# Attention and feed-forward buffers moved to 128-byte boundaries of their partition

## The chip, the cores and the metric

The kernel runs on one core of one Trainium2 chip. The metric is device time in microseconds; a kernel's time is the median of its runs. The kernel before has three runs: 1780.32, 1777.41 and 1779.52 us, so its median is 1779.52 us.

## What is computed

The reference is a decoder trunk of two layers on 256 tokens of width 1024, all in float32:

```
for l in range(2):
    h = h + hybrid_mixer(rmsnorm(h, norm_mix_g[l]), ...)
    h = h + memory_cross_attention(rmsnorm(h, norm_mem_g[l]), rmsnorm(mem, mem_norm_g[l]), ...)
    hn = rmsnorm(h, norm_ffn_g[l])
    h = h + (dense_swiglu(hn, ...) if l == 0 else moe_swiglu(hn, ...))
return rmsnorm(h, final_norm_g)
```

The mixer has four heads of differential attention and eight of forgetting attention. The dense feed-forward part is 2816 wide. The routed one has 8 experts of width 3584, of which each token takes two.

## The kernel before

**Weights.** Every weight matrix passes through SBUF once, in units of 1 MB (128 partitions by 2048 floats). SP loads a unit into one of six slots of `raw` (L269) and waits, before a slot is loaded again, until the unit in it has been split. ScalarE rounds the unit to the reduced format fp32r into `w_hi` (L394), VectorE forms `w_lo` = `raw` - `w_hi` (L671); both have three slots. TensorE then multiplies. There are 433 units: 97 in the two layers up to the experts, 336 (8 times 42) for the experts.

**Products.** Activations are split in the same way. Each product is three matmuls of the helper `mm3` (L1169 to L1171): high by high, high by low, low by high. The activation is the operand that is loaded into the array (128 by 128, its rows one LDWEIGHTS, shown as PEld), and the weight streams past it, 512 columns at a time:

```
pe.matmul(o, xh, wh, start=first, stop=False, **kw)
pe.matmul(o, xh, wl, start=False, stop=False, **kw)
return pe.matmul(o, xl, wh, start=False, stop=last, **kw)
```

**Which activation is loaded where.** The projections of both layers and the first half of the dense feed-forward part load `x_hi` and `x_lo` (`unit`). The second half of the dense part loads `g_hi` and `g_lo` (`down`). An expert gathers its tokens, at most 128, into `xe_hi` and `xe_lo` by 32 matmuls of `pick` and `hn` (`gather`, L1487), runs 28 units on these (`up`) and 14 units on `g_hi` and `g_lo` (`down1`), and its result `ye` is given back to the tokens one expert later by 8 matmuls with `pick_t` (`scatter`, L1496). Attention keeps `proj`, `kv`, `qkt` and `decay`, and multiplies them in plain float32. Transposes go through TensorE as well, with `ident` streaming.

**Order.** Each engine has its own instruction list, written out by hand, and waits on semaphores. TensorE waits for a unit's `w_lo` (`lo_split`), ScalarE's split of a unit waits until TensorE has used the unit three before it (`unit_used`), VectorE's waits for ScalarE's (`hi_split`), SP's load waits for VectorE's split of the unit six before it.

**Memory.** Buffers are allocated one behind the other by `sb`, each at the next multiple of 32 bytes of its partition. `raw` begins at byte 16,512, which is 129 times 128. `raw`, `w_hi`, `w_lo`, `h`, `hn`, `x_hi`, `x_lo` and `junk` are each a whole multiple of 128 bytes long, so each of them begins at a multiple of 128: `x_hi` at 131,200, `x_lo` at 139,392. Behind them come the small tables, from `gain` (260 bytes) to `n_over`; rounded up to 32 bytes each, they take 9,760 bytes, 76 times 128 and 32 more. The attention buffers and the feed-forward buffers lie behind these, over each other, as the two are never alive together. Every one is a multiple of 128 bytes long, so every one begins 32 bytes past a multiple of 128: `proj` and `gate` at 159,392, `g_hi` at 163,488, `g_lo` at 171,680, `xe_hi` at 179,872, `xe_lo` and `kv` at 183,968, `qkt` at 200,352. `ident`, `tri`, `mask` and `slots` are at the same 32 bytes past a multiple.

Of the kernel before, what the change touches and what calls it, by code (L numbers as in the profile page):

```python
# [18 lines left out]
F32 = mybir.dt.float32  # L19
F32R = mybir.dt.float32r  # L20
# [6 lines left out]
P = 128  # L27
SEQ, D = 256, 1024
TT = SEQ // P
KT = D // P  # L30
LAYERS = 2
HD = 64
N_DIFF, N_FOX = 4, 8
# [6 lines left out]
D_IN = C_FL + N_FOX  # L40
# [5 lines left out]

COLS = 512
UNIT = 2048
RAW, SPLIT = 6, 3

U_IN, U_MKV, U_OUT, U_MQ, U_MO, U_FFN = 0, 12, 20, 24, 28, 32
# [11 lines left out]
SPAN = P + SEQ  # L63
# [27 lines left out]
def trunk(nc, t, out):  # L91

    ctx = ExitStack()
    with ctx:
        def sb(name, shape, dt=F32, stack=ctx):
            return stack.enter_context(nc.sbuf_tensor(name, shape, dt))

        def sem(name):
            return ctx.enter_context(nc.semaphore(name))


        raw = sb("raw", [P, RAW, UNIT])
        w_hi = sb("w_hi", [P, SPLIT, UNIT], F32R)
        w_lo = sb("w_lo", [P, SPLIT, UNIT], F32R)
        h = sb("h", [P, TT, D])
        hn = sb("hn", [P, TT, D])
        x_hi = sb("x_hi", [P, KT, SEQ], F32R)
        x_lo = sb("x_lo", [P, KT, SEQ], F32R)
        junk = sb("junk", [P, D], BF16)
        gain = sb("gain", [P, 65])  # L110
        ident = sb("ident", [P, P])
        tri = sb("tri", [P, SEQ])
        mask = sb("mask", [P, SPAN])
        slots = sb("slots", [P, P])
        eight = sb("eight", [P, N_EXP])
        sub_g = sb("sub_g", [P, LAYERS, P])
        fox_b = sb("fox_b", [P, LAYERS * N_FOX])
        eps_c = sb("eps_c", [P, 2])
        pos_i = sb("pos_i", [P, TT], I32)
        cs = sb("cs", [P, 2, TT, ROPE_HALF])  # L120
        small = sb("small", [P, 3, KT * 8])
        s_hi = sb("s_hi", [P, 3, KT * 8], F32R)
        s_lo = sb("s_lo", [P, 3, KT * 8], F32R)
        stat = sb("stat", [P, 8, 8])
        sub = sb("sub", [P, 5, 8])
        newton = sb("newton", [P, 2])
# [9 lines left out]
        n_over = sb("n_over", [P, 1], I32)  # L136

        attn = ExitStack()
        proj = sb("proj", [P, TT, D_IN - N_FOX], stack=attn)
        kv = sb("kv", [P, TT, 2 * D], stack=attn)  # L140
        qkt = sb("qkt", [P, 16, SEQ], stack=attn)
        decay = sb("decay", [P, N_FOX, SPAN], stack=attn)
        attn.close()
        ffn = ExitStack()
        gate = sb("gate", [P, TT, COLS], stack=ffn)
        g_hi = sb("g_hi", [P, 2, 4, SEQ], F32R, stack=ffn)
        g_lo = sb("g_lo", [P, 2, 4, SEQ], F32R, stack=ffn)
        xe_hi = sb("xe_hi", [P, KT, P], F32R, stack=ffn)
        xe_lo = sb("xe_lo", [P, KT, P], F32R, stack=ffn)
        ye = sb("ye", [P, D], stack=ffn)  # L150
        pick = sb("pick", [P, TT, P], stack=ffn)
        pick_t = sb("pick_t", [P, TT, P], stack=ffn)
        ffn_g = sb("ffn_g", [P, D], stack=ffn)
        fin_g = sb("fin_g", [P, D], stack=ffn)
        result = sb("result", [P, TT, D], stack=ffn)
        ffn.close()

        mixed = proj[:, :, 0:D]
# [1439 lines left out]
```

## Time and profile before

| | |
|---|---|
| runs | 1777.41 to 1780.32 us, median 1779.52 us |
| span of the profiled execution (first to last instruction) | 1776.3 us |
| instructions in it | 22,459 |
| TensorE busy | 1727.1 us, 97% |
| VectorE, ScalarE busy | 1301.4 us, 73%; 1086.4 us, 61% |
| weight loads of the array (beside the matmuls) | 1398.2 us, 79% |
| DMA | 460.45 MB, mean 259 GB/s |

The profiled execution is known by its span, which leaves out what lies ahead of the first and behind the last instruction; the median run is 3.2 us longer than this span. A matmul's end is modelled in the profile, and matmuls overlap, so their pace is read from their starts and not from their durations.

### The profile page before, as it was taken

Reading aid. Unit: us, or ns where it says so; the run is one execution under the profiler, and the core shown is the slowest. Engines: PE = TensorE matmul, PEld = TensorE weight load, DVE = VectorE, ACT = ScalarE, POOL = GpSimd, SP = SyncE. Lnnn points to the kernel's source line nnn. Section 1 sums busy time; section 2 is a strip of 40 time slices with the busy share of each in tenths; the row PEclk is TensorE's granted clock in tenths of the full one; section 3 lists DMA queues with packets and bytes.
Section 4 is the critical chain, followed back from the end, with each engine's and each line's share of the span. In section 5 each row is a group of like instructions: output and inputs, shape, how many; then the busy total and the mean of one; then the engine's idle time right before and its main releaser. Section 6 shows DMA issues by size and latency. Waiting matters only on the chain.

```text
span 1776.3 us, 22459 instructions
## 1 busy us (share of the span) xinstructions
PE 1727.1 (97%) x8010; PEld 1398.2 (79%) x8010; DVE 1301.4 (73%) x1309; ACT 1086.4 (61%) x1039; POOL 5.1 (0%) x17
## 2 busy tenths in 40 slices
PE   7999999999999999899999999999999999999997
PEld 5877877888787787688788788788788788788785
DVE  6565655545656665588888888888888888888886
ACT  5356545334435654477677677677676777677674
POOL 0000000000000000000000000000000000000000
PEclk9999999999999999899999999999999999999999
DMA  9622435555553242399999899899899899999993
GB/s 304 228 96 71 166 106 179 190 184 171 194 198 105 72 166 95 125 332 362 338 337 368 309 369 362 307 356 374 310 357 361 313 361 339 333 361 341 341 360 125
DMA packets 204030, 460.45 MB, mean 259 GB/s; under 512 B 10512, under 2 KB 13264, under 8 KB 203984
## 3 DMA queue, kind: packets, MB, share of 16 engines
q1 hardware_dynamic: 202816, 456.69, 72.4%
q0 software_dynamic: 592, 2.10, 0.4%
q10 hardware_dynamic: 576, 1.05, 0.2%
q8 instruction: 28, 0.46, 0.1%
q14 instruction: 18, 0.15, 0.0%
HBM read 458.76 MB, written 1.05 MB: 259 GB/s over the span
## 4 chain that ended last, share of the span: by engine, by line
PE 93%; DVE 2%; ACT 2%; SPq 1%; issue 1%; DMA 0%; DVEq 0%; ACTq 0%
PE ps L1169 27%; PE ps L1171 27%; PE ps L1170 27%; PE ps L1496 2%; PE ps L1487 2%; PE ps L1520 1%; PE ps L1199 1%; PE ps L1401 1%; PE ps L1300 1%; PE ps L1379 1%; PE ps L1299 1%; PE ps L1310 0%; DVE w_lo L671 0%; ACT w_hi L394 0%; DMA kv<-mem 0%
## 5 line engine op out<-in xcount | busy, mean ns | idle before, releaser
L671 DVE TENSOR_TENSOR w_lo<-raw,w_hi 128x2048 fp32r<-128x2048 f32 x433 | 989.7, 2291 | 264.8 <-ACT w_hi L394 262.7
L394 ACT ACTIVATE w_hi<-raw 128x2048 fp32r<-128x2048 f32 x433 | 829.8, 1917 | 297.3 <-PE ps L1171 292.9
L1169 PE MATMUL ps<-w_hi,xe_hi 128*128 128x512 f32 x896 | 358.5, 400 | 1.4 <-DVE xe_lo L1070 1.4
L1171 PE MATMUL ps<-w_hi,xe_lo 128*128 128x512 f32 x896 | 354.1, 395 | 0.0
L1170 PE MATMUL ps<-w_lo,xe_hi 128*128 128x512 f32 x896 | 354.1, 395 | 0.0
L1169 PE MATMUL ps<-w_hi,x_hi 128*128 128x512 f32 (+1 forms) x704 | 275.3, 391 | 3.5 <-DVE w_lo L671 2.8
L1170 PE MATMUL ps<-w_lo,x_hi 128*128 128x512 f32 (+1 forms) x704 | 272.0, 386 | 0.0
L1171 PE MATMUL ps<-w_hi,x_lo 128*128 128x512 f32 (+1 forms) x704 | 271.8, 386 | 0.0
L1169 PE MATMUL ps<-w_hi,g_hi 128*128 128x512 f32 x536 | 212.8, 397 | 3.1 <-DVE g_lo L1111 1.7
L1170 PE MATMUL ps<-w_lo,g_hi 128*128 128x512 f32 x536 | 211.9, 395 | 0.0
L1171 PE MATMUL ps<-w_hi,g_lo 128*128 128x512 f32 x536 | 211.9, 395 | 0.0
L1171 PEld LDWEIGHTS ps<-w_hi,xe_lo 128*128 128x128 f32 x896 | 168.3, 188 | 40.6
L1169 PEld LDWEIGHTS ps<-w_hi,xe_hi 128*128 128x128 f32 x896 | 168.4, 188 | 40.1 <-issue 1.6
L1170 PEld LDWEIGHTS ps<-w_lo,xe_hi 128*128 128x128 f32 x896 | 168.5, 188 | 38.3
L1169 PEld LDWEIGHTS ps<-w_hi,x_hi 128*128 128x128 f32 x704 | 133.2, 189 | 34.2 <-DVE w_lo L671 4.1
L1171 PEld LDWEIGHTS ps<-w_hi,x_lo 128*128 128x128 f32 x704 | 133.0, 189 | 26.8
L1170 PEld LDWEIGHTS ps<-w_lo,x_hi 128*128 128x128 f32 x704 | 133.2, 189 | 25.4
L1169 PEld LDWEIGHTS ps<-w_hi,g_hi 128*128 128x128 f32 x536 | 100.7, 188 | 27.4 <-DVE g_lo L1111 1.9
L1171 PEld LDWEIGHTS ps<-w_hi,g_lo 128*128 128x128 f32 x536 | 100.7, 188 | 24.3
L1170 PEld LDWEIGHTS ps<-w_lo,g_hi 128*128 128x128 f32 x536 | 100.7, 188 | 23.9
L405 ACT ACTIVATE x_hi<-ps,gain 128x256 fp32r<-128x256 f32 x96 | 37.7, 480 | 50.5 <-PE ps L1199 50.5
L626 ACT ACTIVATE g_hi<-ps 128x512 fp32r<-128x512 f32 x48 | 28.7, 599 | 63.3 <-PE ps L1520 63.3
(243 smaller groups left out, 1101.7 us busy)
## 6 DMA issues: line engine op xcount, KB each, us to landing
raw<-w_e SPq DMA_DIRECT2D x336, 1024.0 KB, 6.8
raw<-w_ff SPq DMA_DIRECT2D x33, 1024.0 KB, 5.0
raw<-w_in SPq DMA_DIRECT2D x24, 1024.0 KB, 5.4
raw<-w_mkv SPq DMA_DIRECT2D x16, 1024.0 KB, 5.0
raw<-w_out SPq DMA_DIRECT2D x8, 1024.0 KB, 5.0
raw<-w_mq SPq DMA_DIRECT2D x8, 1024.0 KB, 5.0
raw<-w_mo SPq DMA_DIRECT2D x8, 1024.0 KB, 6.1
h<-x SPq DMA_DIRECT2D x1, 1024.0 KB, 5.1
```

The costliest lines, as they stand in the source:

```text
L394: act.activation(w_hi[:, n % SPLIT, :], raw[:, n % RAW, :], ACT.Copy).then_inc(hi_split, 1)
L405: act.activation(x_hi[:, k, :], ps[:, turn_bank(tn, g), (k % 2) * SEQ:(k % 2 + 1) * SEQ], ACT.Copy, scale=gain[:, c:c + 1]).then_inc(hi_tu ...
L626: act.activation(g_hi[:, 0, :, 0:P], ps[:, 4, :].rearrange("p (b n) -> p b n", b=4), ACT.Copy).then_inc(e_hi, 1)
L671: dve.tensor_tensor(w_lo[:, n % SPLIT, :], raw[:, n % RAW, :], w_hi[:, n % SPLIT, :].bitcast(F32), ALU.subtract).then_inc(lo_split, 1)
L1169: pe.matmul(o, xh, wh, start=first, stop=False, **kw)
L1170: pe.matmul(o, xh, wl, start=False, stop=False, **kw)
L1171: return pe.matmul(o, xl, wh, start=False, stop=last, **kw)
L1199: ins = pe.transpose(ps[:, turn_bank(tn, g), c:c + P], src[:, tt, k * P:(k + 1) * P], ident[:, :])
L1299: pe.matmul(ps[:, 4 + m % 2, 0:P], q[:, 0:P], k[:, 0:P], start=True, stop=True)
L1300: pe.matmul(ps[:, 4 + m % 2, P:SPAN], q[:, P:SEQ], k, start=True, stop=True).then_inc(scored, 1)
L1487: ins = pe.matmul(ps[:, 5 + g, k * P:(k + 1) * P], hn[:, tt, c:c + P], pick[:, tt, :], start=tt == 0, stop=tt == 1)
L1496: pe.matmul(ps[:, bank, :], pick_t[:, tt, :], ye[:, c * COLS:(c + 1) * COLS], start=True, stop=True).then_inc(scattered, 1)
```

## The change

`sb` gets an argument for the alignment, 32 bytes as before unless it is given. The four attention buffers and the eleven feed-forward buffers ask for 128. `gain` and `eight` move down the list of small tables, behind `sub_g`, `small`, `s_hi` and `s_lo`, which move up. No instruction is added, removed or moved.

```diff
+LINE = 128
-        def sb(name, shape, dt=F32, stack=ctx):
-            return stack.enter_context(nc.sbuf_tensor(name, shape, dt))
+        def sb(name, shape, dt=F32, stack=ctx, align=32):
+            return stack.enter_context(nc.sbuf_tensor(name, shape, dt, align_bytes=align))
...
         junk = sb("junk", [P, D], BF16)
-        gain = sb("gain", [P, 65])
         ident = sb("ident", [P, P])
         tri = sb("tri", [P, SEQ])
         mask = sb("mask", [P, SPAN])
         slots = sb("slots", [P, P])
+        sub_g = sb("sub_g", [P, LAYERS, P])
+        small = sb("small", [P, 3, KT * 8])
+        s_hi = sb("s_hi", [P, 3, KT * 8], F32R)
+        s_lo = sb("s_lo", [P, 3, KT * 8], F32R)
+        gain = sb("gain", [P, 65])
         eight = sb("eight", [P, N_EXP])
-        sub_g = sb("sub_g", [P, LAYERS, P])
         fox_b = sb("fox_b", [P, LAYERS * N_FOX])
...
-        small = sb("small", [P, 3, KT * 8])
-        s_hi = sb("s_hi", [P, 3, KT * 8], F32R)
-        s_lo = sb("s_lo", [P, 3, KT * 8], F32R)
...
-        proj = sb("proj", [P, TT, D_IN - N_FOX], stack=attn)
+        proj = sb("proj", [P, TT, D_IN - N_FOX], stack=attn, align=LINE)
...
-        gate = sb("gate", [P, TT, COLS], stack=ffn)
-        g_hi = sb("g_hi", [P, 2, 4, SEQ], F32R, stack=ffn)
+        gate = sb("gate", [P, TT, COLS], stack=ffn, align=LINE)
+        g_hi = sb("g_hi", [P, 2, 4, SEQ], F32R, stack=ffn, align=LINE)
...
-        xe_hi = sb("xe_hi", [P, KT, P], F32R, stack=ffn)
+        xe_hi = sb("xe_hi", [P, KT, P], F32R, stack=ffn, align=LINE)
...
```

The same `align=LINE` is added to `kv`, `qkt`, `decay`, `g_lo`, `xe_lo`, `ye`, `pick`, `pick_t`, `ffn_g`, `fin_g` and `result`. By the sizes, the whole of the attention and feed-forward region moves up by 96 bytes, to 159,488 (1246 times 128), and every buffer in it then begins at a multiple of 128. So do `ident`, `tri`, `mask`, `slots`, `sub_g`, `small`, `s_hi`, `s_lo` and `gain`.

## Rows read from the trace of the kernel before

**Rows 1.** The page, span and part 1: busy us (share of the span) and instructions.

```profile
span 1776.3 us, 22459 instructions
PE 1727.1 (97%) x8010; PEld 1398.2 (79%) x8010; DVE 1301.4 (73%) x1309; ACT 1086.4 (61%) x1039; POOL 5.1 (0%) x17
```

**Rows 2.** The page, part 4: the chain that ended last, share by engine.

```profile
PE 93%; DVE 2%; ACT 2%; SPq 1%; issue 1%; DMA 0%; DVEq 0%; ACTq 0%
```

**Rows 3.** Groups by line and shape: count | busy us, mean ns | idle before.

```profile
L1169 PE MATMUL ps<-w_hi,xe_hi 128*128 128x512 f32 x896 | 358.5, 400 | 1.4 <-DVE xe_lo L1070 1.4
...
L1169 PE MATMUL ps<-w_hi,x_hi 128*128 128x512 f32 x672 | 266.2, 396 | 3.5 <-DVE w_lo L671 2.8 <-DVE x_lo L682 0.7
...
L1169 PE MATMUL ps<-w_hi,g_hi 128*128 128x512 f32 x536 | 212.8, 397 | 3.1 <-DVE g_lo L1111 1.7 <-DVE g_lo L976 1.4
```

**Rows 4.** Timeline of PE from 42 us, first projection: start us, us, instruction.

```profile
42.00 0.39 PE L1171 MATMUL ps<-w_hi,x_lo 128*128 128x512 f32 x1
...
51.97 0.39 PE L1170 MATMUL ps<-w_lo,x_hi 128*128 128x512 f32 x1
```

**Rows 5.** Timeline of PE from 420 us, dense feed-forward part, second half.

```profile
420.10 0.40 PE L1169 MATMUL ps<-w_hi,g_hi 128*128 128x512 f32 x1
...
426.40 0.40 PE L1169 MATMUL ps<-w_hi,g_hi 128*128 128x512 f32 x1
```

**Rows 6.** Timeline of PE from 907 us, second expert, on `xe`.

```profile
907.34 0.40 PE L1170 MATMUL ps<-w_lo,xe_hi 128*128 128x512 f32 x1
...
912.47 0.40 PE L1171 MATMUL ps<-w_hi,xe_lo 128*128 128x512 f32 x1
```

**Rows 7.** Line 1169, 300 to 430 us: weight loads, ns minimum/median/maximum.

```profile
L1169 PEld LDWEIGHTS ps<-w_hi,x_hi x122: 187/188/190, 299.9 to 418.5; 128*128 128x128 f32 x122
...
L1169 PEld LDWEIGHTS ps<-w_hi,g_hi x64: 187/188/188, 317.6 to 429.7; 128*128 128x128 f32 x64
```

**Rows 8.** Chain that ended last, in order of time: start us, us, what.

```profile
236.22 1.73 PE ps L1401 x8
237.95 1.73 PE ps L1379 x8
...
733.83 5.75 PE ps L1487 x32
...
859.99 3.57 PE ps L1487 x32
...
987.81 3.57 PE ps L1487 x32
```

**Rows 9.** Groups by line and shape, ACT and DVE with 512 columns.

```profile
L1107 DVE TENSOR_TENSOR gate<-ps,gate 128x512 f32<-128x512 f32 x48 | 32.8, 684 | 0.0
...
L520 ACT ACTIVATE qkt<-ps 128x512 f32<-128x512 f32 x16 | 8.7, 595 | 9.3 <-PE ps L1369 9.3
...
L537 ACT ACTIVATE hn<-ps 128x512 f32<-128x512 f32 x8 | 4.8, 596 | 0.5 <-PE ps L1391 0.5
...
L1010 DVE TENSOR_TENSOR h<-h,ps 128x512 f32<-128x512 f32 x4 | 2.6, 680 | 0.0
```

**Rows 10.** Waits from 750 to 1750 us, the experts: total us, times, longest.

```profile
ACT w_hi L394 <- PE ps L1171: 128.1, 212, 0.9
...
PEld ps L1169 <- DVE w_lo L671: 0.2, 1, 0.2
```

**Rows 11.** Timeline of DVE from 886.9 us: the split of the second expert's seventh unit.

```profile
887.09 2.28 DVE L671 TENSOR_TENSOR w_lo<-raw,w_hi 128x2048 fp32r<-128x2048 f32 x1
```

**Rows 12.** Timeline of PE from 889.5 us: TensorE's first matmul on that unit.

```profile
889.88 0.40 PE L1169 MATMUL ps<-w_hi,xe_hi 128*128 128x512 f32 x1
```

**Rows 13.** Stages: us, busy PE, PEld, DVE, ACT, POOL, PEclk, DMA share, GB/s.

```profile
30.00:33.00 3.00, 3.00 (x15) 2.49 (x14) 2.79 (x11) 2.92 (x2) 0.00 (x0) 1.00 1.05 386
...
885.00:987.00 102.00, 102.00 (x450) 82.36 (x449) 88.31 (x52) 74.70 (x48) 0.00 (x0) 1.00 0.96 346
...
733.80:736.00 2.20, 2.17 (x10) 2.20 (x11) 1.54 (x9) 0.00 (x0) 0.00 (x0) 0.50 0.03 7
```

More of the change, by code:

```diff
@@ L138, in trunk @@
         attn = ExitStack()
-        proj = sb("proj", [P, TT, D_IN - N_FOX], stack=attn)
-        kv = sb("kv", [P, TT, 2 * D], stack=attn)
-        qkt = sb("qkt", [P, 16, SEQ], stack=attn)
-        decay = sb("decay", [P, N_FOX, SPAN], stack=attn)
+        proj = sb("proj", [P, TT, D_IN - N_FOX], stack=attn, align=LINE)
+        kv = sb("kv", [P, TT, 2 * D], stack=attn, align=LINE)
+        qkt = sb("qkt", [P, 16, SEQ], stack=attn, align=LINE)
+        decay = sb("decay", [P, N_FOX, SPAN], stack=attn, align=LINE)
         attn.close()
         ffn = ExitStack()
-        gate = sb("gate", [P, TT, COLS], stack=ffn)
-        g_hi = sb("g_hi", [P, 2, 4, SEQ], F32R, stack=ffn)
-        g_lo = sb("g_lo", [P, 2, 4, SEQ], F32R, stack=ffn)
-        xe_hi = sb("xe_hi", [P, KT, P], F32R, stack=ffn)
[L149 to L155, printed above, removed]
+        gate = sb("gate", [P, TT, COLS], stack=ffn, align=LINE)
+        g_hi = sb("g_hi", [P, 2, 4, SEQ], F32R, stack=ffn, align=LINE)
+        g_lo = sb("g_lo", [P, 2, 4, SEQ], F32R, stack=ffn, align=LINE)
+        xe_hi = sb("xe_hi", [P, KT, P], F32R, stack=ffn, align=LINE)
+        xe_lo = sb("xe_lo", [P, KT, P], F32R, stack=ffn, align=LINE)
+        ye = sb("ye", [P, D], stack=ffn, align=LINE)
+        pick = sb("pick", [P, TT, P], stack=ffn, align=LINE)
+        pick_t = sb("pick_t", [P, TT, P], stack=ffn, align=LINE)
+        ffn_g = sb("ffn_g", [P, D], stack=ffn, align=LINE)
+        fin_g = sb("fin_g", [P, D], stack=ffn, align=LINE)
+        result = sb("result", [P, TT, D], stack=ffn, align=LINE)
         ffn.close()
```

## The prediction

> **What bounds the kernel now.** I read the page first. TensorE is busy 97% of the span, and no other compute engine over 73% [rows 1]; the chain of waits that ends last runs through TensorE for 93% of its length [rows 2]. So a change counts as far as it changes how fast TensorE gets through its list, or makes it wait. The change alters no instruction, only addresses. The question is therefore whether any instruction's time depends on where its operands begin, and I went to the rows that do the same work on operands at different addresses.
>
> The groups by line and shape show the bulk of the list: matmuls with 512 columns, on each of the three lines of `mm3` 896 that load `xe`, 672 that load `x`, 536 that load `g` [rows 3]. Their streamed operands are the same (`w_hi`, `w_lo`, at multiples of 128 before and after); what differs is the loaded one: `x_hi` and `x_lo` begin at multiples of 128, `g` and `xe` 32 bytes past one. The mean durations there are of no use, as ends are modelled; I took the pace from starts in the timeline.
>
> - On `x`, 42.00 to 51.97 us, 44 intervals: 9.97 / 44 = 226.6 ns [rows 4].
> - On `g` in the dense part, 420.10 to 426.40 us, 27 intervals: 6.30 / 27 = 233.3 ns [rows 5].
> - On `xe` in an expert, 907.34 to 912.47 us, 22 intervals: 5.13 / 22 = 233.2 ns [rows 6].
>
> What the reader is to see: TensorE waits for nothing in these stretches, and still a matmul takes 6.7 ns more on the operands that begin 32 bytes past a boundary. It isn't the load on memory: the slow `g` pace stands in the dense part, between `x` matmuls. It isn't the pattern of PSUM banks either: `unit` and `down` change bank with every `mm3`, `up` stays in one, and the split into 226.6 and 233.3 follows the loaded operand and not the bank. The weight load itself does not show it, 188 ns for both [rows 7], so I don't know by what mechanism; the pace is what I cost.
>
> **The change part by part.**
>
> *The loaded operands of `mm3`.* All of `g` and `xe` come to multiples of 128, where `x` is now. I take `x`'s pace for them: 6.7 ns less for each of 3 x (896 + 536) = 4296 matmuls [rows 3], 28.8 us. 4032 of them are the experts' (8 x 42 units x 12), 264 the dense part's: 27.0 and 1.8 us. The bounds: 0, if it is not the alignment, and 28.8; nothing in the rows is faster than `x`, and a loss would need a pace above 233 that no row shows. I take the upper end, since the nearest row, the same three lines on `x`, is exactly the state after the change.
>
> *The other matmuls.* 8010 - 4296 - 2112 on `x` = 1602, plain float32 and small ones, many with operands that move (`qkt`, `kv`, `pick`, `gate`, `ident`). Eight matmuls of 256 columns take 1.73 us with both operands in `qkt`, 32 bytes past a boundary, and 1.73 us with the loaded one in `hn`, on a boundary [rows 8]. That is the same within 0.01 us, or 1.3 ns each: 0 taken, bounds 2 us either way.
>
> *ScalarE and VectorE.* Writing 512 columns to `hn`, on a boundary, takes 596 ns and to `qkt`, off it, 595; VectorE's sum on `h`, on a boundary, 680 and its product on `gate`, off it, 684 [rows 9]. The most that this could give is 4 ns an instruction on engines that lie beside TensorE, so 0; both together make 4% of the chain [rows 2], and 0.6% of that is 0.4 us, either way. The small tables that change places are operands of such instructions and go with them. Transfers into moved buffers are few (`mem` twice, two gains, the four of the result), and nothing is moved in any queue: 0.
>
> *What is late next.* An expert takes 987.81 - 859.99 = 127.8 us from gather to gather [rows 8], and 504 x 6.7 ns = 3.4 us of it go, so everything that feeds TensorE has to come 2.6% faster. (a) ScalarE's splits wait 128.1 us in the experts for TensorE to give a slot back, and TensorE's loads wait 0.2 us for a split [rows 10]: the splits follow TensorE, not the other way. Their tightest place is the seventh unit of an expert, behind the scatter: its split ends at 887.09 + 2.28 = 889.37 [rows 11], TensorE comes to it at 889.88 [rows 12], 0.51 us later. VectorE runs without a gap there while TensorE does four units, each 12 x 6.7 = 80 ns shorter; 0.51 - 0.32 leaves 0.19 us. I take 0.2 us lost in all, and 2 us as the bound. (b) The loads: 42 units of 1.049 MB in 127.8 us are 345 GB/s, in 124.4 us 354. With slots free, the queue held 386 GB/s near the start; in an expert it shows 346 at a busy share of 0.96 [rows 13]. There is room up to 386, but the share says not much: a rival below.
>
> **Sum.** 1779.5 - 28.8 + 0.2, rounded 1751. Against the profiled execution it is 1776.3 - 28.6 = 1747.7 us of span; the median of the runs is 3.2 us longer than that span, and I carry this over.
>
> **A rule against it.** The Trainium skill, page "SBUF — State Buffer", section "Door 1: The DMA port swizzle", says that SBUF is read in lines of 16 bytes and that an access pays when it crosses to a new line. A start 32 bytes past a boundary is already on such a line, so by that rule the change gives nothing and the sum would be 1779.5. The two paces [rows 4 to 6] speak against it, unless something other than the start tells `x` from `g` and `xe`; rival 1 is that case, and the rule stands or falls with it.
>
> **The rivals.**
>
> 1. *No change, 1779.5 us.* The 6.7 ns belong to something else in which `x` differs from `g` and `xe`: where they lie in the partition (`x` below byte 147,584, the others above 163,488), or what else touches those buffers. For it: every buffer off the boundary is also high up, so no row separates the two; the weight loads show equal times. Against it: region and use are not known from any row to cost anything, and the difference is the same for `g` and `xe`, which are written, read and reused quite differently. Also under this case: the alignment counts, but 128 is not what decides. `x` is on 128, which speaks against that.
>
> 2. *The loads take back about half, 1765 us.* If the queue gives no more in the experts than some 349 GB/s, just over what it shows [rows 13], an expert can't be shorter than 44.04 / 349 = 126.2 us; 1.6 us x 8 + 1.8 = 14.6 us are left. For it: a busy share of 0.96. Against it: 386 GB/s earlier, and ScalarE's splits wait for TensorE, not for a landing [rows 10].
>
> 3. *Slower, about 1787 us.* The faster draw makes one load per expert land late; TensorE stands still, the granted clock drops, and the next stretch runs at the lower of its two levels. The trace has this once, ahead of the first expert: the granted clock is 0.50 at 733.8 to 736 us [rows 13], and the 32 gather matmuls take 5.75 us there against 3.57 later [rows 8], 2.2 us. With a standstill of 2.4 us ahead, the loss is 4.6 us for each expert; less the 3.4 us gained, 1.2 x 8, less 1.8 from the dense part: 7.8 us slower. It decides from a loss of 3.6 us per expert on. Against it: no load is late now, and the demand rises 2.7% only.
>
> **How the numbers follow.** The forecast has 0.82, no change 0.10, half 0.05, slower 0.03. A measurement of this kernel can tell some 0.2% (3.6 us) from no change; the forecast and rival 2 are faster by more: 0.87, same 0.10, slower 0.03. The range begins at 1747, 4 us below the forecast (2 us of other matmuls, 0.4 of the other engines, the rest the runs' own spread), and reaches to 1766, over the case of half; no change and slower are left out, and a few in a hundred at the edges.
>
> **What would show it.** Right: starts on `g` and `xe` 226.6 ns apart, `x` as before, gather to gather 124.4 us, the seventh unit's slack near 0.2 us, ScalarE's splits still waiting for TensorE, 350 GB/s or over in the experts. Wrong: 233 ns on `g` or `xe` (rival 1), or the new pace with TensorE idle behind `w_lo` and ScalarE behind `raw` (rival 2), and a granted clock of 0.5 within the experts (rival 3).

## The result and the profile after

The kernel after takes 1776.85 us, the median of 20 runs (1773.78 to 1779.21), and 20 runs of the kernel before beside them 1779.70 us. The ratio is 0.9984 with a 95% interval of 0.9978 to 0.9990: a gain of 2.85 us, where 28.5 were forecast. The prediction was wrong, and its range, 1747 to 1766 us, does not hold the result.

The page of the kernel after, span and part 1, has the numbers of [rows 1] almost unchanged:

```profile
span 1774.9 us, 22459 instructions
PE 1724.7 (97%) x8010; PEld 1401.2 (79%) x8010; DVE 1301.1 (73%) x1309; ACT 1086.4 (61%) x1039; POOL 5.1 (0%) x17
```

The timeline of TensorE of the kernel after, at the same three kinds of place as [rows 4 to 6] (its code is one line longer, so L1170 to L1172 are the lines of `mm3`):

```profile
43.57 0.39 PE L1170 MATMUL ps<-w_hi,x_hi 128*128 128x512 f32 x1
...
53.77 0.39 PE L1170 MATMUL ps<-w_hi,x_hi 128*128 128x512 f32 x1
...
445.65 0.39 PE L1170 MATMUL ps<-w_hi,g_hi 128*128 128x512 f32 x1
...
455.64 0.40 PE L1171 MATMUL ps<-w_lo,g_hi 128*128 128x512 f32 x1
...
903.78 0.40 PE L1170 MATMUL ps<-w_hi,xe_hi 128*128 128x512 f32 x1
...
914.01 0.39 PE L1172 MATMUL ps<-w_hi,xe_lo 128*128 128x512 f32 x1
```

On `x` 45 intervals take 10.20 us, 226.7 ns each, as before. On `g` 43 take 9.99 us, 232.3 ns, and on `xe` 44 take 10.23 us, 232.5 ns. The reader is to see that `g` and `xe`, now on multiples of 128 like `x`, lost about 1 ns of the 6.7 that were to go. That is nearly the whole miss.

The chain of waits of the kernel after, in order of time (start us, us, what):

```profile
236.13 1.73 PE ps L1380 x8
...
238.30 1.73 PE ps L1402 x8
...
331.23 0.87 PE ps L1416 x8
...
398.89 0.87 PE ps L1416 x8
...
735.86 5.72 PE ps L1488 x32
861.68 3.57 PE ps L1488 x32
...
989.08 3.57 PE ps L1488 x32
...
1626.04 3.57 PE ps L1488 x32
```

And three rows of the same view of the kernel before, beside those of [rows 8]:

```profile
329.17 0.87 PE ps L1415 x8
...
396.90 0.87 PE ps L1415 x8
...
1626.87 3.57 PE ps L1487 x32
```

Gather to gather is 989.08 - 861.68 = 127.40 us, against 127.82 before. From the first gather to the last (seven experts) it was 1626.87 - 733.83 = 893.04 us and is 1626.04 - 735.86 = 890.18: 2.86 us less, about the measured gain. The profiled span itself shrank by only 1.4 us, as the first gather began some 2 us later, at 735.86 instead of 733.83 us. I don't lay that to the change: e5 and e9 below are one program, and their first gathers begin at 730.83 and 733.61 us. Between the two rounds of transposes of `gate` shown for the dense part lie 96 matmuls on `g`, with 192 on `x`; the stretch went from 396.90 - 329.17 = 67.73 us to 67.66.

### The profile page after: what moved, and what is told of

Same layout as the page of the kernel before. It is cut to its first block, busy times and chain, and to the rows that moved or that the text cites. A ratio compares the mean times of both kernels' runs of the same rounds, so it can differ in the third digit from the quotient of the medians.

```text
span 1774.9 us, 22459 instructions
## 1 busy us (share of the span) xinstructions
PE 1724.7 (97%) x8010; PEld 1401.2 (79%) x8010; DVE 1301.1 (73%) x1309; ACT 1086.4 (61%) x1039; POOL 5.1 (0%) x17
## 4 chain that ended last, share of the span: by engine, by line
PE 93%; DVE 2%; ACT 2%; SPq 1%; issue 1%; DMA 0%; DVEq 0%; ACTq 0%
PE ps L1170 27%; PE ps L1172 27%; PE ps L1171 27%; PE ps L1497 2%; PE ps L1488 2%; PE ps L1521 1%; PE ps L1200 1%; PE ps L1402 1%; PE ps L1301 1%; PE ps L1380 1%; PE ps L1300 1%; PE ps L1311 0%; DVE w_lo L672 0%; ACT w_hi L395 0%; DMA kv<-mem 0%
## 5 line engine op out<-in xcount | busy, mean ns | idle before, releaser
L1170 PE MATMUL ps<-w_hi,xe_hi 128*128 128x512 f32 x896 | 357.6, 399 | 1.4 <-DVE xe_lo L1071 1.4
L1172 PE MATMUL ps<-w_hi,xe_lo 128*128 128x512 f32 x896 | 353.7, 395 | 0.0
L1170 PE MATMUL ps<-w_hi,x_hi 128*128 128x512 f32 (+1 forms) x704 | 275.8, 392 | 4.7 <-DVE w_lo L672 4.0
L1172 PE MATMUL ps<-w_hi,x_lo 128*128 128x512 f32 (+1 forms) x704 | 272.4, 387 | 0.0
L1170 PE MATMUL ps<-w_hi,g_hi 128*128 128x512 f32 x536 | 212.3, 396 | 3.1 <-DVE g_lo L1112 1.7
L1172 PE MATMUL ps<-w_hi,g_lo 128*128 128x512 f32 x536 | 211.3, 394 | 0.0
L1172 PEld LDWEIGHTS ps<-w_hi,xe_lo 128*128 128x128 f32 x896 | 168.7, 188 | 39.3
L1170 PEld LDWEIGHTS ps<-w_hi,xe_hi 128*128 128x128 f32 x896 | 168.9, 188 | 39.1 <-issue 1.6
L1170 PEld LDWEIGHTS ps<-w_hi,x_hi 128*128 128x128 f32 x704 | 133.4, 190 | 35.5 <-DVE w_lo L672 5.3
L1172 PEld LDWEIGHTS ps<-w_hi,x_lo 128*128 128x128 f32 x704 | 133.3, 189 | 27.1
L1170 PEld LDWEIGHTS ps<-w_hi,g_hi 128*128 128x128 f32 x536 | 101.1, 189 | 26.7 <-DVE g_lo L1112 1.9
L1172 PEld LDWEIGHTS ps<-w_hi,g_lo 128*128 128x128 f32 x536 | 101.0, 188 | 23.6
L627 ACT ACTIVATE g_hi<-ps 128x512 fp32r<-128x512 f32 x48 | 28.8, 600 | 62.8 <-PE ps L1521 62.8
```

Of the source, the lines that this page charges most:

```text
L627: act.activation(g_hi[:, 0, :, 0:P], ps[:, 4, :].rearrange("p (b n) -> p b n", b=4), ACT.Copy).then_inc(e_hi, 1)
```

## The experiments

Two theories stand after the result. **Phase**: what counts is where the loaded operand begins against the streamed weights, modulo some number above 128. `x_hi` lies 131,200 - 65,664 = 65,536 bytes past `w_hi`, 256 times 256; `w_lo` lies 24,576 = 96 times 256 past it. After the change `g_hi` is at 163,584, so 97,920 bytes past `w_hi`: 382 times 256 and 128 more. Before, it was 32 past, and so was `xe`. In what follows the distance to `w_hi` modulo 256 is called the phase: `x` has 0, `g` and `xe` had 32 and now have 128. **Place or use**: as in rival 1, something else tells `x` from `g` and `xe`, their region of the partition or what writes them.

**e1_same_phase**: `g` and `xe` brought to phase 0, 384 bytes higher up still.

```diff
         ffn = ExitStack()
+        sb("pad", [P, 96], stack=ffn)
         gate = sb("gate", [P, TT, COLS], stack=ffn, align=LINE)
```

> The changed kernel with 384 bytes more ahead of the feed-forward buffers, so that g_hi, g_lo, xe_hi and xe_lo begin, counted from the start of w_hi, at a multiple of 4096 bytes, as x_hi and x_lo do (128 past a multiple of 512; in the changed kernel they are 256 past one). Phase theory (what counts is where the loaded operand begins relative to the streamed one, on a scale coarser than 128 bytes): starts on g and xe 226.7 ns apart instead of 232.4, 4296 x 5.7 ns = 24 us less than the changed kernel, about 1752 us. Location theory (x is faster because it lies lower in the partition): 232.4 ns as in the changed kernel, about 1777 us. Alignment theory (128 bytes were enough): 232.4 ns too.

1756.09 us, against 1779.87 for the kernel before: ratio 0.9861 (0.9845 to 0.9878). The timeline of TensorE of this kernel, dense part and second expert:

```profile
445.60 0.40 PE L1171 MATMUL ps<-w_hi,g_hi 128*128 128x512 f32 x1
...
455.58 0.39 PE L1173 MATMUL ps<-w_hi,g_lo 128*128 128x512 f32 x1
...
899.26 0.40 PE L1171 MATMUL ps<-w_hi,xe_hi 128*128 128x512 f32 x1
...
909.04 0.39 PE L1172 MATMUL ps<-w_lo,xe_hi 128*128 128x512 f32 x1
```

`g`: 9.98 / 44 = 226.8 ns. `xe`: 9.78 / 43 = 227.4 ns. Its chain of waits:

```profile
332.04 0.87 PE ps L1417 x8
...
399.14 0.87 PE ps L1417 x8
...
982.74 3.57 PE ps L1489 x32
...
1107.59 3.57 PE ps L1489 x32
```

67.10 us for the 96 matmuls on `g`, and 124.85 us from gather to gather. So the 6.7 ns are to be had by address alone (on `xe` all but 0.7 of them; the time is some 4 us above what I expected), and 128 was not the number. An expert's span, set against the 127.82 us before, says what its 504 matmuls (336 on `xe`, 168 on `g`) gained together; what each buffer gained is read from the starts.

**e2_two_phases**: `g` to phase 0, `xe` left at 128.

```diff
+        sb("pad", [P, 32], stack=ffn)
         gate = sb("gate", [P, TT, COLS], stack=ffn, align=LINE)
...
+        sb("pad2", [P, 32], stack=ffn)
         xe_hi = sb("xe_hi", [P, KT, P], F32R, stack=ffn, align=LINE)
```

> The changed kernel with 128 bytes more ahead of the feed-forward buffers and 128 more ahead of xe_hi: g begins 256 bytes, xe 384 bytes past w_hi's phase of 512 (128 both in the changed kernel). Phase theory: if the scale is 256 bytes, g at 226.7 ns and xe at 232.4; if it is 512 or more, neither at 226.7. Location theory: both stay at 232.4 ns.

1768.78 us in one run. Its chain of waits:

```profile
985.08 3.57 PE ps L1490 x32
...
1111.84 3.57 PE ps L1490 x32
```

126.76 us, 1.06 less than before. By the starts of its whole trace a matmul takes 227.7 ns on `g` in the experts and 232.7 on `xe`, where before they took 233.3 and 233.2: 168 x 5.6 + 336 x 0.5 ns = 1.1 us. The stretch of the dense part with 96 on `g` takes 67.10 us, as in e1. Each operand has the pace of its own phase: `g` is fast and `xe` is not. `g` lies 383 times 256 bytes past `w_hi` here, an odd multiple, so 512 bytes are not needed.

**e3_region_first**: the attention and feed-forward region put ahead of `raw`, so that `g` and `xe` lie low and `x` high, all phases kept.

```diff
+        cs = sb("cs", [P, 2, TT, ROPE_HALF])
+        attn = ExitStack()
...
+        ffn.close()
+        hold = sb("hold", [P, 17408])
+        negmax = sb("negmax", [P, MAPS, TT])
+        esum = sb("esum", [P, MAPS, TT])
+        einv = sb("einv", [P, MAPS, TT])
         raw = sb("raw", [P, RAW, UNIT])
```

> The changed kernel with the attention and feed-forward buffers allocated ahead of raw and everything else behind them, so that g and xe lie at bytes 20,736 to 45,312 and x_hi, x_lo at 201,344 to 217,728; every start has the same phase of 8192 to w_hi, and the same of 512 in itself, as in the changed kernel. Location theory: g and xe go to 226.7 ns, x to 232 or more. Phase theory: x stays at 226.7, g and xe at 232.4, about 1777 us.

1776.86 us in one run, that of the kernel after. The timeline of TensorE of this kernel:

```profile
44.07 0.39 PE L1171 MATMUL ps<-w_hi,x_hi 128*128 128x512 f32 x1
...
54.05 0.39 PE L1173 MATMUL ps<-w_hi,x_lo 128*128 128x512 f32 x1
...
904.03 0.40 PE L1171 MATMUL ps<-w_hi,xe_hi 128*128 128x512 f32 x1
...
914.26 0.39 PE L1173 MATMUL ps<-w_hi,xe_lo 128*128 128x512 f32 x1
```

`x`, now high up, 9.98 / 44 = 226.8 ns; `xe`, now at the low end, 10.23 / 44 = 232.5. The theory of the place falls.

**e4_x_off**: `x` put to phase 32. The pad also moves what lies between `x` and the attention buffers, so `ident` and the small tables come to phase 32 with it; `g` and `xe` stay at 128.

```diff
+        sb("pad", [P, 8])
         x_hi = sb("x_hi", [P, KT, SEQ], F32R)
```

> The changed kernel with 32 bytes more ahead of x_hi, so that x_hi and x_lo begin 32 bytes past w_hi's phase of 512, as g and xe did in the kernel before; the feed-forward buffers stay where the change put them. Phase theory: x goes from 226.7 to 233.3 ns, 2016 x 6.7 = 13 us more, about 1790 us. Location theory: x stays at 226.7 ns.

1791.24 us in one run, slower than both kernels. The timeline of TensorE:

```profile
43.90 0.40 PE L1171 MATMUL ps<-w_hi,x_hi 128*128 128x512 f32 x1
...
54.17 0.40 PE L1173 MATMUL ps<-w_hi,x_lo 128*128 128x512 f32 x1
```

10.27 / 44 = 233.4 ns on `x`. So the use falls too: `x` is slow as soon as it has the phase that `g` had. It isn't `ident`, which was at 32 in the kernel before as well, with `x` at 226.6 ns [rows 4]. The 2016 matmuls of 512 columns on `x` at 6.7 ns are 13.5 us, and 1791.24 - 1776.85 is 14.4. That the two lie so close is partly chance: the experts too are longer here, 1001.71 - 873.99 = 127.72 us from gather to gather against 127.40, some 2.6 us in eight, which e10 lays to `ident`.

**e5_all_shifted** and **e9_best**, the same program, first with one run and then with four: `cs` (128 bytes) is allocated ahead of `raw`, which moves everything from `raw` to the small tables ahead of `cs`'s old place by 128 bytes, `w_hi`, `w_lo`, `x` and `ident` with it, and leaves `g` and `xe` where the change puts them. The phases of `x`, `g` and `xe` all become 0.

```diff
+        cs = sb("cs", [P, 2, TT, ROPE_HALF])
         raw = sb("raw", [P, RAW, UNIT])
...
-        cs = sb("cs", [P, 2, TT, ROPE_HALF])
```

> The changed kernel with cs (128 bytes) allocated ahead of raw, so that raw, w_hi, w_lo, x_hi and x_lo move up by 128 bytes and begin at multiples of 256, while g and xe stay where the change put them, also at multiples of 256. Relative phase (the loaded operand has to begin a multiple of 256 bytes away from the streamed one): x, g and xe all at 226.7 ns, about 1756 us as e1. Absolute phase (the loaded operand has to begin 128 past a multiple of 256, wherever the streamed one is): x, g and xe all at 232 ns or more, 2016 x 5.5 = 11 us above the changed kernel, about 1788 us.

1752.85 us in one run. The timeline of TensorE of e5, on `xe`:

```profile
895.50 0.40 PE L1170 MATMUL ps<-w_hi,xe_hi 128*128 128x512 f32 x1
...
905.28 0.39 PE L1171 MATMUL ps<-w_lo,xe_hi 128*128 128x512 f32 x1
```

227.4 ns over 43 intervals, though `xe` has not moved by a byte against the kernel after: the weights have, with what lies around them. In e1 the weights and `x` begin 128 past a multiple of 256, here on one, and `x` takes 226.6 ns here and 226.7 there. It is the distance that counts, not the address.

In all of these runs `raw`, `w_hi` and `w_lo` move together. So the distances alone leave a rival: it could be the work of the other engines on `raw` and the weights that slows TensorE, and not its own second operand. The trace of the kernel before speaks against it. At the start of the first expert there are 2.7 us in which no other engine works and no transfer runs (the columns are those of [rows 13], the second view is the timeline of TensorE):

```profile
741.40:744.10 2.70, 2.70 (x13) 2.20 (x12) 0.00 (x0) 0.00 (x0) 0.00 (x0) 1.00 0.00 0
```

```profile
741.40 0.39 PE L1170 MATMUL ps<-w_lo,xe_hi 128*128 128x512 f32 x1
...
744.19 0.40 PE L1170 MATMUL ps<-w_lo,xe_hi 128*128 128x512 f32 x1
```

2.79 / 12 = 232.5 ns on `xe` at phase 32: TensorE is slow by itself. What it reads there besides `xe` is the streamed weights.

> The same program as e5, timed in five rounds: the change, and raw to x_lo moved up by 128 bytes, so that every operand that mm3 loads begins a multiple of 256 bytes from the weights that stream past it. Phase theory: g and xe at 226.8 to 227.4 ns, 4296 x 6.1 = 26 us less than the kernel before, ratio 0.985 to 0.987. Absolute phase or chance in the one run of e5: nothing under the changed kernel's 0.9984.

1754.34 us (1753.28 to 1756.54, four runs), the kernel before 1779.59: ratio 0.9857 (0.9840 to 0.9873). This version beats both kernels. Its chain of waits:

```profile
982.97 3.57 PE ps L1488 x32
...
1107.81 3.57 PE ps L1488 x32
```

The wait of TensorE's loads for a split from 735 to 860 us in e9, the first expert:

```profile
PEld ps L1170 <- DVE w_lo L672: 0.5, 1, 0.5
```

Eight experts at 127.82 - 124.84 = 2.98 us are 23.8 us, the dense part's 264 matmuls 1.8, and the one wait of 0.2 us before [rows 10] is now 0.5: 25.3, where 1779.59 - 1754.34 = 25.25 was measured. So close an agreement is partly luck, as the profiled executions of this one program differ by more: the first gather takes 6.51 us in e9 and 5.34 in e5, against 5.75 before.

**e7_order_only** and **e8_align_only**: the change in its two halves.

```diff
-        proj = sb("proj", [P, TT, D_IN - N_FOX], stack=attn, align=LINE)
+        proj = sb("proj", [P, TT, D_IN - N_FOX], stack=attn)
...
```

e7 keeps the new order of the small tables and drops the alignment, so `g` and `xe` are again at phase 32 and `ident`, `tri` and the tables behind them at their new places. e8 keeps the alignment and the old order.

> One half of the change alone: the small tables in the new order, no 128-byte alignment. ident, tri, mask and slots come to multiples of 128, g and xe stay 32 bytes past w_hi's phase. Phase theory: g and xe at 233.3 ns as before, the plain float32 matmuls unchanged, ratio to the kernel before 1.000 within 0.001. If the gain of the change came from ident or the tables: 0.9984.

> The other half alone: the 128-byte alignment with the small tables in the old order, so ident, tri, mask and slots stay off 128. g and xe come 128 past w_hi's phase of 256, as in the changed kernel. Phase theory: g and xe at 232.4 ns, 0.9 ns x 4296 = 4 us less than before, ratio 0.998, as the whole change. If the gain came from the tables: 1.000.

e7: 1779.70 us against 1778.71, ratio 1.0004 (0.9994 to 1.0013), 127.83 us from gather to gather; no gain. e8: 1778.38 us, ratio 0.9996 (0.9986 to 1.0005), 127.73 us; the whole change has 127.40, so e8 missed what I expected of it. The alignment gives 0.09 us of an expert by itself and 0.42 together with the new order.

**e10_ident_off**: the kernel after, with `ident` alone back at phase 32.

```diff
-        ident = sb("ident", [P, P])
         tri = sb("tri", [P, SEQ])
...
         gain = sb("gain", [P, 65])
+        ident = sb("ident", [P, P])
```

> The changed kernel with ident alone put back to 32 bytes past w_hi's phase of 256, where it was before; g and xe stay 128 past it, all other tables at multiples of 128. If ident's place explains why the alignment alone gave 232.9 ns and the whole change 232.4: g and xe at 232.9 to 233.0 ns, with intervals of 229, 237 and 238 ns. If another of the tables does, or chance: 232.4 ns, with intervals of 228, 230, 233 and 241 ns.

1776.47 us in one run, which can't tell it from the kernel after. Its chain of waits can:

```profile
986.95 3.57 PE ps L1488 x32
...
1114.67 3.57 PE ps L1488 x32
```

127.72 us, that of e8 within 0.01. `ident` is what the order brought: it streams in the transposes that stand between the stretches on `xe` and on `g`. In the third expert the first stretch of 48 matmuls on `xe` has the same pace in both kernels, 232.5 ns; in the third stretch the 47 intervals take 1039.31 - 1028.26 = 11.05 us here and 1041.40 - 1030.39 = 11.01 in the kernel after. So the phase of an operand that streams ahead of a stretch changes how the stretch runs. These spans repeat closely: with `g` and `xe` at phase 128, the three kernels that have `ident` at 32 (e4, e8, e10, each at another place) take 127.72 to 127.73 us, and the two that have it at 0 (after and e3) 127.39 to 127.40. So the 0.3 us are no scatter. Over eight experts they are 2.6 us; whether that shows in the time is left open by the single run.

**e6_finer, e11_minus32_plus16, e12_minus16_minus96**: other phases, `g` and `xe` at 64 and 192, at 224 and 16, at 240 and 160. The edit of e6; the other two have pads of 52 and 12, and of 56 and 44, with `align=16` on all the buffers of the part:

```diff
+        sb("pad", [P, 72], stack=ffn)
         gate = sb("gate", [P, TT, COLS], stack=ffn)
...
+        sb("pad2", [P, 32], stack=ffn)
         xe_hi = sb("xe_hi", [P, KT, P], F32R, stack=ffn)
```

> The changed kernel with the feed-forward buffers at other places: g begins 64 bytes, xe 192 bytes past a multiple of 256 from w_hi. Phase theory with a scale of 256: both between 232 and 234 ns, so 1776 to 1781 us. If the scale were 64 bytes for some reason not seen yet, 226.7 ns for both and 1756 us.

> The changed kernel with g 224 bytes (32 short of 256) and xe 16 bytes past w_hi's phase of 256. Known so far, in ns: 0 gives 226.7, 32 and 64 give 233.3, 128 gives 232.4 to 233, 192 gives 229.6. If the pace rises steadily with the distance short of a multiple of 256: g at about 228; if only exact multiples are fast, 232 or more. For xe at 16, half of the way from 0 to 32: about 230, or 233 if any bytes past a multiple cost all.

> The changed kernel with g 240 bytes (16 short of 256) and xe 160 bytes (96 short) past w_hi's phase of 256. Steady rise with the distance short of a multiple: g at 227.4, xe at about 231. If only exact multiples are fast: both at 232 or more.

One run each: 1769.52, 1774.44 and 1769.07 us. The chain of waits of e6:

```profile
985.98 3.57 PE ps L1490 x32
...
1112.67 3.57 PE ps L1490 x32
```

126.69 us. In e11 the gathers begin at 859.32, 986.84, 1114.08 and 1241.60 us: the spans alternate between 127.52 and 127.24, with the same instructions in every expert. The chain of waits of e12, with the dense part:

```profile
329.24 0.87 PE ps L1418 x8
...
396.33 0.87 PE ps L1418 x8
...
983.55 3.57 PE ps L1490 x32
...
1110.57 3.57 PE ps L1490 x32
```

The timeline of TensorE of e11, two stretches on `xe` of one expert, ahead of and behind the scatter and the transposes:

```profile
995.85 0.39 PE L1172 MATMUL ps<-w_hi,xe_hi 128*128 128x512 f32 x1
...
1006.50 0.39 PE L1174 MATMUL ps<-w_hi,xe_lo 128*128 128x512 f32 x1
...
1011.52 0.39 PE L1172 MATMUL ps<-w_hi,xe_hi 128*128 128x512 f32 x1
...
1021.78 0.39 PE L1174 MATMUL ps<-w_hi,xe_lo 128*128 128x512 f32 x1
```

10.65 / 47 = 226.6 ns in the first, 10.26 / 44 = 233.2 in the second: at phase 16 the same buffer runs at either pace, and keeps it for a whole stretch. At the phases between, a mean is thus one of stretches. In e6 and e11 the stretch of the dense part with 96 matmuls on `g` takes 67.76 us, as slow as before, so what an expert gained is `xe`'s. In e12 it takes 67.09 us, full pace, while the timeline has `xe` at 233.2 ns; what an expert gained is then `g`'s. Together, in ns per matmul, the mean over all starts of a trace that follow one another on one buffer (intervals over 300 ns, which hold a wait, left out):

| phase, bytes | pace | from |
|---|---|---|
| 0 | 227.1 to 227.3 (`x`), 226.8 to 226.9 (`g`), 227.4 (`xe`); 227.6 (`g`, with `xe` at 128) | before, after, e1, e5, e9; e2 |
| 16 | 231.8 (`xe`), stretches from 226.6 to 233.4 | e11 |
| 32 | 233.2 to 233.3 (`g`, `xe`), 233.3 (`x`) | before, e4 |
| 64 | 233.3 (`g`) | e6 |
| 128 | 232.3 to 233.1 | after, e2, e3, e4, e8, e10 |
| 160 | 233.3 (`xe`) | e12 |
| 192 | 229.6 (`xe`) | e6 |
| 224 | 233.3 (`g`) | e11 |
| 240 | 227.2 (`g`, dense part), 228.1 (`g`, experts) | e12 |

Neither 16, 32, 64 nor 128 bytes is a period, and the cost doesn't grow evenly with the distance from 0. Of the phases tried, only 0 was fast in every stretch. My expectations came out in part: 64, 160 and 224 are slow, as they would be if only a multiple of 256 is fast, but 192 and 240 are faster than that, and 16 is now the one and now the other.

## Why the prediction was wrong, by its own steps

**What bounds the kernel** held: TensorE's pace sets the time, and each experiment moved the time the way it moved that pace, by the same amount within the some 3 us by which single runs differ. The pace of 6.7 ns between `x` and the others was rightly read as one of address.

**The step that failed** is in the first part of the change: "I take the upper end, since the nearest row, the same three lines on `x`, is exactly the state after the change." It wasn't. `x` differs from the old `g` and `xe` in two things, that it lies on a multiple of 128 and that it lies a multiple of 256 from the weights that stream past it. The addresses that I had written down hold both, and the change gives `g` and `xe` only the first. The term of 28.8 us came to 8 x 0.42 + 0.2 = 3.6 us by the spans, and to 2.85 by the runs.

**The rivals.** What happened is the last part of rival 1, that the alignment counts, but 128 is not what decides. I set it aside with "`x` is on 128, which speaks against that", which is no argument: `x` would also be on 128 if 256 decided, and `x` is at 128 past a multiple of 256 itself. The rest of rival 1, place and use, falls with e3 and e4. The change could test rivals 2 and 3 only a little, as the pace hardly rose; e9 tests them. Rival 2 did not come there: at 124.84 us for 42 units of 1.049 MB the loads run at 353 GB/s, and the time follows TensorE's pace. Nor did rival 3: TensorE waited once for a split, 0.5 us in the first expert, and no expert behind it stretched.

**The terms taken at 0** held. Eight plain matmuls of 256 columns take 1.73 us with `qkt` for both operands, and 1.73 with `kv`, now 128 instead of 32 past a multiple of 256 from the loaded `hn`, streaming (L1402 after), both as in [rows 8]; `qkt` against itself is at phase 0 in both kernels. VectorE and ScalarE are busy for 1301.1 and 1086.4 us, against 1301.4 and 1086.4 [rows 1]. One of them held only roughly: `ident` was counted among the operands that cost nothing, and its phase moves an expert by 0.3 us (e10), by way of the matmuls behind it.

**What is late next** was tested by e1 and e9 rather than by the change. The waits of the kernel after from 750 to 1750 us and its stage from 885 us answer to [rows 10, 13]:

```profile
ACT w_hi L395 <- PE ps L1172: 125.9, 212, 0.9
...
PEld ps L1170 <- DVE w_lo L672: 0.2, 1, 0.2
```

```profile
885.00:987.00 102.00, 102.00 (x453) 82.83 (x452) 89.11 (x53) 74.79 (x49) 0.00 (x0) 1.00 0.96 348
```

ScalarE still waits for TensorE, the granted clock stays at 1.00, and the loads give what is asked for. In e9 the wait for a split is 0.5 us, 0.3 more than before, where a loss of 0.2 was taken and 2 was the bound. The forecast of 124.4 us per expert would have been 0.4 us short even at phase 0, mostly since `xe` comes to 227.4 ns and not to 226.6.

**The rule.** By the Trainium skill, page "SBUF — State Buffer", section "Door 1: The DMA port swizzle", SBUF is read in lines of 16 bytes, and I worked out from it that a start 32 bytes off costs nothing. The change came out close to what that rule gives, but e4 and e1 don't agree with it: 32 bytes took `x` from 226.6 to 233.4 ns, and another 384 bytes, all of them whole lines, gave `g` and `xe` 1776.85 - 1756.09 = 20.8 us. The measurement decides.

**Open** stays why phase 0 is fast, and why the phases between have the paces they have: no view shows what goes on between the two operands. Nor do the runs say what settles the pace of a stretch: the phase of the transposes' `ident` has a part in it, but in e11 experts of the same instructions alternate between two spans. And they don't say why `xe` at phase 0 has a mean 0.6 ns above the 226.8 of `g`.

## What to carry to other kernels

Where the same matmul runs at two paces on two buffers, write down every way in which their addresses differ, against each other and against the other operand, and try each as a candidate before one is costed as the cause. Here a buffer of 384 bytes, or a table of 128 moved to the front, on top of the change makes it 1.4% of the time, nine times what the rounder alignment gave. "The nearest row is the state after the change" is worth a second look whenever the row is nearest in one property only.

## What the runs showed of the hardware that was not expected

- The pace of an fp32r matmul of 512 columns depends on the distance between where the loaded and the streamed operand begin, modulo 256 bytes: 226.7 ns at 0, up to 233.4 elsewhere. Moving the weights and `x` together by 128 bytes changes nothing on `x` (e5), and no other engine is needed for the loss: 232.5 ns at 32 with all of them and the transfers idle.
- The matmuls alone show it: a weight load has 188 ns at both paces [rows 7], and eight plain float32 matmuls of 256 columns take 1.73 us with `kv` at 32 and at 128.
- At a phase between, the pace is settled per stretch: 226.6 and 233.2 ns on one buffer in one expert (e11). What ran ahead has a part in it: 0.3 us of an expert hang on the phase of the transposes' identity (e4, e8, e10).
